# The first block of a two-block kernel reordered: first norm, first weight block, last split units, latent stage

### Which function is being tuned?

```python
def first_block(...):
    cos, sin = rope_tables(positions)
    h = x
    # layer 0
    h = h + short_conv_mixer(rms_norm(h, conv_norm_g), conv_w_in, conv_w, conv_w_out)
    h = h + swiglu_ffn(rms_norm(h, conv_ffn_norm_g), conv_ffn_w13, conv_ffn_w2)
    # layer 1
    k_nope, k_pe, v = shared_mla_kv(h, kv_norm_g, w_dkv, kv_latent_norm_g, w_ukv, cos, sin)
    h = h + mla_mixer(rms_norm(h, mla_norm_g), mla_w_dq, mla_q_norm_g, mla_w_uq, mla_w_o, k_nope, k_pe, v, cos, sin)
    h = h + swiglu_ffn(rms_norm(h, mla_ffn_norm_g), mla_ffn_w13, mla_ffn_w2)
    return rms_norm(h, final_norm_g)
# rms_norm(x, g) = x * rsqrt(mean(x*x) + 1e-6) * g
# short_conv_mixer: b, c, val = split(h @ w_in, 3); (b * conv3(c * val)) @ w_out
# swiglu_ffn: g, u = split(h @ w13, 2); (silu(g) * u) @ w2
# shared_mla_kv: ckv = rms_norm(h) @ w_dkv; c_lat = rms_norm(ckv[:256]); k_pe = rope(ckv[256:]); c_lat @ w_ukv
# mla_mixer: cq = rms_norm(h @ w_dq); q = cq @ w_uq; rope; causal attention; @ w_o
```

### What does the change do?

- At the start three separate semaphores replace one for three constant loads; the first weight block is split in two halves; VectorE writes zeros to `sg`, and TensorE multiplies them ten times before its first real matmul.
- The first norm: all three blocks of the first conv tile are multiplied before the norm's factor is needed; blocks 2 and 3 are split before the root, and the rotary angles are computed while VectorE waits for the root. The sines stay behind the root on ScalarE, with the split of block 4 between.
- conv_out: its first two blocks are multiplied together, each chunk of the input when it is ready, and no longer after all eight. Two `ada_piece` calls move from ffn1 to there.
- ffn1 and ffn2: the last split hidden unit gets buffers of its own (`lasth`, `lastl`), so it is split without a wait for the earlier matmuls; the last `ahead` moves behind the second residual add. Table loads for the root move earlier.
- latent: results 2 to 5 go to banks of `acc`, ScalarE copies them unscaled to `lat`, and the norm factor of the layer drops out of the latent norms through one more square (`eps_square`), which adds one matmul to each of the two sums. Splits and norm steps are reordered.
- attention: `ada_piece` calls come one head earlier, with one at i = 8; the last `ahead` moves into the residual adds.

```diff
+WARM = 10
...
-            return acc[:, 0, 0:T] if name == "qlat" else wk[:, 3, 0:T]
+            return acc[:, 2, 0:T] if name == "qlat" else wk[:, 3, 0:T]
+
+        def squares_of(name):
+            return NORMS[NORM_NO[name]][1] + (1 if name in ("kvlat", "qlat") else 0)
...
+            def first_features(blk):
+
+                for c in range(DC):
+                    if c == 0:
+                        pe.wait_ge(half_lo, 1)
+                    elif c == DC // 2:
+                        ready(blk)
+                    pe.wait_ge(normed, normed_before("conv") + c + 1)
+                    mm = three(wk[:, 0, 0:T], piece(wh, blk, c * P, c * P + P), piece(wl, blk, c * P, c * P + P),
+                               xh[:, c], xl[:, c], c == 0, c == DC - 1)
+                mm.then_inc(block_used, 1)
+
+            def conv_tile(c, blk):
                 wait(pe, gate_copied, c)
-                features(blk, 0, xh, xl, normed_before("conv") if first else None)
-                if first:
-                    pe.wait_ge(const_in, 16 * CONST_LOADS)
-                    norm_sums("conv")
+                features(blk, 0, xh, xl)
                 wait(pe, gated, c)
                 features(after(blk, 1), 1, xh, xl)
                 wait(pe, conved, c)
                 features(after(blk, 2), 2, xh, xl)
 
-            conv_tile(0, block_no(0), True)
+            pe.wait_ge(warm_ready, 1)
+            for k in range(WARM):
+                pe.matmul(wk[:, 3, 0:T], sg[:, 0:P], sg[:], start=True, stop=True)
+            first_features(block_no(0))
+            features(block_no(1), 1, xh, xl)
+            pe.wait_ge(ones_in, 16)
+            norm_sums("conv")
+            features(block_no(2), 2, xh, xl)
             with pe.Fori(1, DC) as c:
-                conv_tile(c, block_no(0, c), False)
+                conv_tile(c, block_no(0, c))
 
             def add_out(stage, ah, al, done, count, norm):
 
-                for c in range(DC):
+                blk = block_no(FIRST[stage])
+                two_features(blk, [blk[0] % RING, (blk[0] + 1) % RING], ah, al, count - DC, each=done)
+                for c in range(2, DC):
                     blk = block_no(FIRST[stage] + c)
-                    if c == 0:
-                        pe.wait_ge(done, count)
...
-                                   hidh[:], hidl[:], start and o % 2 == 0, stop, skip=True)
+                                   (lasth if stop else hidh)[:], (lastl if stop else hidl)[:], start and o % 2 == 0, stop,
+                                   skip=True)
...
-            two_features(lat0, [lat0[0] % RING, (lat0[0] + 1) % RING], xh, xl, base)
+            two_features(lat0, [0, 1], xh, xl, base)
+            features(after(lat0, 2), 0, xh, xl, to=acc)
             norm_sums("mla")
-            for k in range(2, 7):
-                blk = after(lat0, k)
-                wait(pe, lat_read, k - 2)
-                if k == 4:
-                    norm_sums("kvlat")
-                    features(blk, blk[0] % RING, yh, yl, base + DC)
-                elif k < 4:
-                    features(blk, blk[0] % RING, xh, xl)
-                else:
-                    features(blk, blk[0] % RING, yh, yl)
+            features(after(lat0, 3), 1, xh, xl, to=acc)
+            features(after(lat0, 4), 2, yh, yl, base + DC, to=acc)
+            norm_sums("kvlat")
+            features(after(lat0, 5), 3, yh, yl, to=acc)
+            features(after(lat0, 6), 2, yh, yl)
 
             pe.wait_ge(normed, normed_before("kvlat") + KC)
             for k in range(4):
                 blk = block_no(FIRST["ukv"] + k)
                 if k < 2:
-                    pe.wait_ge(lat_read, 6 + k)
+                    pe.wait_ge(lat_read, 2 if k == 0 else 5)
...
+            sc_e.dma_start(gv[:], gains).then_inc(gains_in, 16)
+            sc_e.dma_start(cst[:, 0:P], consts[:, 0:P]).then_inc(ones_in, 16)
+            sc_e.dma_start(pos_i[:], positions.partition_broadcast(P)).then_inc(pos_in, 16)
             nc.scalar.preload_act_table(ACT.Sqrt)
-            sc_e.wait_ge(const_in, 16 * CONST_LOADS)
+            sc_e.wait_ge(gains_in, 16)
             for c in range(DC):
                 sc_e.wait_ge(x_landed[c // 4], 16)
                 nc.scalar.activation(xh[:, c], h[:, c], ACT.Copy, scale=gain("conv", c)).then_inc(normed_hi, 1)
                 if c == 3:
-                    hi(block_no(0))
+                    sc_e.wait_ge(raw_in[0], 16)
+                    nc.scalar.activation(wh[:, 0, 0:512], raw[:, 0, 0:512], ACT.Copy).then_inc(half_hi, 1)
+                    nc.scalar.activation(wh[:, 0, 512:], raw[:, 0, 512:], ACT.Copy).then_inc(hi_ready, 1)
             hi(block_no(1))
             for c in range(DC):
                 square("conv", c, h)
             sc_e.dma_start(cst[:, P:], consts[:, P:]).then_inc(more_const_in, 16)
             sc_e.wait_ge(set_up, 6)
+            ahead(block_no(0))
+            ahead(block_no(1))
             late_root("conv")
...
+            ahead(block_no(2))
             nc.scalar.activation(csilu[:], gv[:, GAIN["c"]:GAIN["c"] + DC], ACT.Silu).then_inc(csilu_ready, 1)
-
             sc_e.wait_ge(angles, 1)
...
-                nc.scalar.preload_act_table(ACT.Sqrt)
+                if norm_name == "ffn1":
+                    nc.scalar.preload_act_table(ACT.Sqrt)
...
+                split_hid(FT - 1, 0, lasth)
+                nc.scalar.preload_act_table(ACT.Sqrt)
                 ahead(last)
...
             ahead(lat0)
-            nc.scalar.preload_act_table(ACT.Sqrt)
             for c in range(DC):
                 square("mla", c, h)
+            ahead(after(lat0, 1))
 
             def mla_hi(c):
 
                 nc.scalar.activation(yh[:, c], h[:, c], ACT.Copy, scale=gain("mla", c)).then_inc(normed_hi, 1)
+
+            def keep(k, to):
+
+                used(after(lat0, k))
+                nc.scalar.activation(lat[:, to], lat_bank[k], ACT.Copy).then_inc(lat_read, 1)
+
+            def latent_squares(name, src, read):
+
+                n = NORMS[NORM_NO[name]][1]
+                wait(sc_e, normed, normed_before(name))
+                for c in range(n):
+                    sc_e.wait_ge(lat_read, read + c + 1)
+                    nc.scalar.activation(sq[:, c], src[:, c], ACT.Square).then_inc(squares, 1)
+
+            def eps_square(name):
+
+                n = NORMS[NORM_NO[name]][1]
+                sc_e.wait_ge(rooted, NORM_NO["mla"] + 1)
+                nc.scalar.activation(sq[:, n], sd[:], ACT.Square, scale=float(np.sqrt(n * EPS))).then_inc(squares, 1)
+
+            def latent_root(name):
+
+                n = NORMS[NORM_NO[name]][1]
+                sc_e.wait_ge(summed, NORM_NO[name] + 1)
+                nc.scalar.activation(sg[:], norm_bank(name), ACT.Sqrt, bias=cols[:, 2:3], scale=1.0 / (n * P)
+                                     ).then_inc(rooted, 1)
+
+            def latent_hi(name, off):
+
+                for c in range(NORMS[NORM_NO[name]][1]):
+                    sc_e.wait_ge(scaled, scaled_before(name) + c + 1)
+                    nc.scalar.activation(lath[:, off + c], sq[:, c], ACT.Copy).then_inc(normed_hi, 1)
 
             for c in range(4):
                 mla_hi(c)
-            ahead(after(lat0, 1))
+            ahead(after(lat0, 2))
+            for c in range(4, DC):
+                mla_hi(c)
+            keep(0, 0)
+            keep(1, 1)
             late_root("mla")
+            ahead(after(lat0, 3))
+            latent_squares("kvlat", lat, 0)
+            eps_square("kvlat")
             sc_e.wait_ge(gs_squared, 1)
             nc.scalar.activation(gs[:], gsq[:], ACT.Sqrt).then_inc(gs_ready, 1)
-            for c in range(4, DC):
-                mla_hi(c)
-            for k in range(2, 7):
-                ahead(after(lat0, k))
-                if k == 3:
-                    norm("kvlat", lat, lat_read, 0, splits=[(lath, 0, None)])
+            ahead(after(lat0, 4))
+            latent_root("kvlat")
+            keep(4, KC)
+            ahead(after(lat0, 5))
+            latent_hi("kvlat", 0)
+            ahead(after(lat0, 6))
+            keep(5, KC + 1)
+            keep(6, KC + 2)
             ukv0 = block_no(FIRST["ukv"])
+            latent_squares("qlat", lat[:, KC:], 2)
+            eps_square("qlat")
             ahead(ukv0)
-            nc.scalar.preload_act_table(ACT.Sqrt)
-            for c in range(QC):
-                square("qlat", c, lat[:, KC:], lat_read, 4)
+            latent_root("qlat")
             ahead(after(ukv0, 1))
-            late_root("qlat")
             ahead(after(ukv0, 2))
-            for c in range(QC):
-                sc_e.wait_ge(scaled, scaled_before("qlat") + c + 1)
-                nc.scalar.activation(lath[:, KC + c], sq[:, c], ACT.Copy).then_inc(normed_hi, 1)
+            latent_hi("qlat", KC)
             ahead(after(ukv0, 3))
...
+                if i == HEADS:
+                    nc.scalar.preload_act_table(ACT.Sqrt)
...
```

(155 more changed lines are left out.)

54 lines of the change are left out of this document (16 added, 38 removed).

### What does the profiler show before the change?

The page is one execution under the profiler, slowest core; times in us unless marked ns, Lnnn a source line. Parts: engine busy times, 40 slices in busy tenths (PEclk is TensorE's granted clock), DMA queues, the critical chain, the costliest instruction groups (busy, mean ns, idle before and its releaser), DMA issues.

```text
span 1691.4 us, 38201 instructions
## 1 busy us (share of the span) xinstructions
PE 1624.1 (96%) x13514; PEld 1589.8 (94%) x13514; DVE 1334.0 (79%) x2152; ACT 870.1 (51%) x1382; POOL 94.4 (6%) x180
## 2 busy tenths in 40 slices
PE   5999999899999999999999999989999999999997
PEld 5999999787999998989999999989999999999997
DVE  4767777886777768677778999978989688888886
ACT  4445444654544457576565444545555554555543
POOL 0000000000000000000000000000000111112120
PEclk9999999999999989999999999999999999999999
DMA  5546777445577845434445667655454677777773
GB/s 183 177 172 224 260 257 253 150 149 175 182 258 256 258 178 175 148 130 138 170 164 199 227 211 227 230 173 168 158 170 157 213 241 242 239 243 242 239 243 121
DMA packets 107467, 338.05 MB, mean 200 GB/s; under 512 B 13296, under 2 KB 29680, under 8 KB 107024
## 3 DMA queue, kind: packets, MB, share of 16 engines
q1 hardware_dynamic: 75600, 275.81, 48.9%
q0 software_dynamic: 13232, 44.19, 8.7%
q10 hardware_dynamic: 18576, 17.28, 3.0%
HBM read 319.79 MB, written 17.43 MB: 199 GB/s over the span
## 4 chain that ended last, share of the span: by engine, by line
PE 81%; DVE 13%; ACT 3%; issue 2%; DMA 1%; ACTq 0%; DVEq 0%; SPq 0%
PE wk L485 14%; PE wk L487 14%; PE wk L486 14%; PE acc L487 10%; PE acc L486 10%; PE acc L485 10%; DVE wl L1509 4%; PE acc L992 3%; ACT wh L1046 1%; PE wk L537 1%; PE wk L694 1%; DVE idx L2156 1%; DVE idx L2160 1%; PE acc L581 1%; DVE eq L2212 1%
## 5 line engine op out<-in xcount | busy, mean ns | idle before, releaser
L1046 ACT ACTIVATE wh<-raw 128x1024 fp32r<-128x1024 f32 x522 | 552.1, 1060 | 485.1 <-PE acc L487 243.9
L1509 DVE TENSOR_TENSOR wl<-raw,wh 128x1024 fp32r<-128x1024 f32 x522 | 638.0, 1224 | 177.3 <-ACT wh L1046 173.1
L485 PE MATMUL wk<-xh,wh 128*128 128x256 f32 x2248 | 640.1, 285 | 29.8 <-DVE wl L1509 26.5
L486 PE MATMUL wk<-xl,wh 128*128 128x256 f32 x2248 | 628.3, 280 | 0.0
L487 PE MATMUL wk<-xh,wl 128*128 128x256 f32 x2248 | 628.1, 279 | 0.0
L485 PEld LDWEIGHTS wk<-xh,wh 128*128 128x128 f32 x2248 | 426.3, 190 | 35.3 <-DVE wl L1509 29.5
L486 PEld LDWEIGHTS wk<-xl,wh 128*128 128x128 f32 x2248 | 427.6, 190 | 0.2
L487 PEld LDWEIGHTS wk<-xh,wl 128*128 128x128 f32 x2248 | 426.4, 190 | 0.0
L485 PE MATMUL acc<-ph,wh 128*128 128x256 f32 x1024 | 282.7, 276 | 2.2 <-DVE pl L2276 2.2
L486 PE MATMUL acc<-pl,wh 128*128 128x256 f32 x1024 | 282.6, 276 | 0.0
L487 PE MATMUL acc<-ph,wl 128*128 128x256 f32 x1024 | 282.6, 276 | 0.0
(11 more groups left out here) (324 smaller groups left out, 2148.1 us busy)
## 6 DMA issues: line engine op xcount, KB each, us to landing
raw<-stream SPq DMA_DIRECT2D x522, 512.0 KB, 4.1
ada_w<-ada POOLq DMA_DIRECT2D x48, 512.0 KB, 4.9
put_off<-acts ACTq DMA_DIRECT2D x125, 128.0 KB, 3.1
acts<-put_off POOLq DMA_DIRECT2D x125, 128.0 KB, 3.1
bias<-band_bias POOLq DMA_DIRECT2D x1, 1536.0 KB, 6.8
h<-x_in SPq DMA_DIRECT2D x2, 512.0 KB, 6.3
sk<-sub_keys POOLq DMA_DIRECT2D x1, 1024.0 KB, 9.4
out<-sq SPq DMA_DIRECT2D x1, 1024.0 KB, 3.9
```

The lines of the kernel that those rows point to most:

```text
L485: pe.matmul(out_ap, a_hi, b_hi, start=start, stop=False, skip_group_check=skip)
L486: pe.matmul(out_ap, a_hi, b_lo, start=False, stop=False, skip_group_check=skip)
L1046: nc.scalar.activation(wh[:, blk[0] % RING], raw[:, blk[0] % RING], ACT.Copy).then_inc(hi_ready, 1)
L1509: v.tensor_tensor(wl[:, s], raw[:, s], wh[:, s].bitcast(F32), ALU.subtract).then_inc(lo_ready, 1)
```

### How fast was the old version?

| | |
|---|---|
| time, median of 3 runs (range) | 1692.45 us (1691.16 to 1692.99) |
| time of the profiled execution | 1693.08 us |
| its span | 1691.4 us |
| mean granted TensorE clock | 0.99 of full |
| PE matmul | 1624.1 us busy (96%), 13514 matmuls |
| PE weight load | 1589.8 us (94%) |
| VectorE (DVE) | 1334.0 us (79%) |
| ScalarE (ACT) | 870.1 us (51%) |
| GpSimd (POOL) | 94.4 us (6%) |
| DMA | 338.05 MB, mean 200 GB/s |
| chain that ended last | PE 81%, DVE 13%, ACT 3%, issue 2%, DMA 1% |

### What was predicted before the run?

TensorE, busy for 96% of the span, was taken to bound the kernel. Gains of 10.5 + 3.5 + 5 + 1.3 + 1.9 + 1.3 = 23.5 us took 1692.45 to 1669 us, between 1662 and 1677.

### What happened to the run time?

Faster: a run takes 1.5% less time than it did.

In the first comparison the changed kernel took 1674.44 us (median of 4 runs, 1666.58 to 1681.53), the kernel before 1692.72 us (4 runs, 1691.16 to 1701.79): a ratio of 0.9854 with a 95% interval of 0.9807 to 0.9900, so 18.3 us less by the medians. The four times of the changed kernel fall into two pairs, 1666.58 and 1667.75, and 1681.13 and 1681.53. The profiled execution is one of the longer pair (1681.53 us, span 1679.8 us).

The account below looks back on a forecast made before the run.

Parts of the forecast that it names:

- The start, 10.5 us: First norm and first conv blocks: TensorE begins near 10 instead of 13.6 us, fourth block near 25, a gain of 10.5 us.
- conv_out, 3.5 us: At conv_out TensorE idles 3.6 us at mean clock 0.89; two blocks together cover the last chunk, gaining 3.5 with the clock.
- The latent stage with the last hidden unit ahead of it, 5 us: Latent stage and just before: of 7.6 us idle, 5 gained, after 0.9 for two more sums and some new wait.
- Attention and the ends, 1.9 + 1.3 us, and 1.3 at the end of ffn2: Moved pieces give 1.9 us, ends and tables 1.3, and the second of the last hidden units 1.3 more.
- The second block, 0: Second block: no term in the sum; nearly all the change touches was said to lie in the first block.
- The strongest way to be slower: Conv and latent stages: reordered splits arrive late, TensorE waits, its clock falls, ending at 1698 us; chance of slower 0.03.

### Why the prediction came out as it did

The main cause of the measured outcome is that TensorE, which was busy for 96% of the span, lost less time to waits and to the half clock in the first block: about 20 us, half of it at the start. A kernel with only the new start had every product from the fourth block to the end of attention at least 10.1 us earlier than the kernel before, and its median was 9.1 us lower (1687.1 against 1696.2 us). With the whole change the start of the first block's last feed-forward came 20.2 us earlier in one profiled execution, and 23.9 us in another. The medians differ by 18.3 us in one comparison (1674.4 against 1692.7) and by 28.2 in the other (1668.0 against 1696.2). In the traces, stages that the change doesn't touch take up to 14 us more or less from one execution to the next, which is enough for that; the executions without a trace can't be looked into.

So the mechanism forecast for the first block was right, and the total came out partly by luck. I had forecast 1669 us, between 1662 and 1677. Of eight executions of the changed kernel five lie in that range and three above it, at 1681 to 1684 us, and 1674.4 is only the middle between 1667.75 and 1681.13, where none lies.

- *The start, 10.5 us.* Right: the fourth block came 11.7 us earlier, and 10.6 us of lead were left at the end of conv_in, after a new wait of 0.54 us for the split of the sixth block. The first activation went from 9.64 to 6.17 us and the first product from 13.60 to 9.17, where I had said near 10. Multiplying the third block ahead of the norm's factor, with the angles in the wait for it, brought the fourth block to 23.80 us, where I had said near 25; the wait there was 1.34 us, not 3. Putting only the angles back behind the factor made that wait 3.94 us, moved the fourth block 2.64 us, and brought back 3.4 us of half clock. The ten products of zeros ahead of the first real one were not counted as a term, and without them the fourth block came 0.47 us later: the waits absorbed most of what the slower products cost.
- *conv_out, 3.5 us.* Right: the lead went from 10.6 to 13.8 us, and stayed at 10.5 in the kernel with only the new start. The wait for the last chunk (3.6 us) became one of 1.7 us for the split of the second block, and the clock no longer fell.
- *The latent stage with the last hidden unit ahead of it, 5 us.* The sum was right: from the end of conv_out to the end of ukv the lead grew by 4.7 us (13.8 to 18.5), 1.1 of it at the last hidden unit. With the latent stage alone put back, the stretch from the first latent blocks to the end of ukv took 43.3 us, against 41.0 and 40.8 with the new stage and 44.6 before: the stage itself gives 2.3 to 2.5 us. The other 1.3 go, by argument, to the table load of 1.28 us moved out of it; that wasn't tried alone.
- *Attention and the ends, 1.9 + 1.3 us, and 1.3 at the end of ffn2.* The lead rose by 3.0 us over attention and by 1.2 over ffn2, near the forecast. The wait for `pr` didn't go whole (1.9 us fell to 0.8), but the wait of 0.8 us for `yl` behind it went too, and the one for `xl` behind attention fell from 1.1 to 0.4. What failed is the unsaid step that the clock stays as it was: in the profiled execution a longer stretch of half clock took back 1.3 us behind attention and 1.6 behind ffn2, and these 2.9 us are most of what the 19.8 us at the beginning of the second block lack to 23.5. The windows show it, for the kernel before and then the change:

```profile
426.00:441.00 15.00, 15.00 (x107) 14.58 (x106) 9.06 (x12) 7.68 (x10) 0.00 (x0) 0.89 0.33 107
610.00:632.00 22.00, 22.00 (x140) 21.58 (x139) 11.48 (x27) 10.11 (x20) 1.58 (x3) 0.77 0.37 140
```

```profile
405.00:420.00 15.00, 15.00 (x94) 14.64 (x93) 7.82 (x10) 5.87 (x8) 0.00 (x0) 0.77 0.34 107
590.00:612.00 22.00, 22.00 (x128) 21.62 (x128) 10.75 (x25) 8.88 (x18) 1.57 (x3) 0.69 0.37 133
```

A mean of 0.89 over 15 us is 3.3 us at half clock, 0.77 is 6.9; at the second place it is 10.1 and 13.6 us. TensorE was never idle in these windows; before the clock fell it did the sums of squares and the small one-column products. The second execution of the same program kept the whole clock at the first place (window 400 to 420 us):

```profile
400.00:420.00 20.00, 20.00 (x160) 19.58 (x159) 14.18 (x21) 11.09 (x18) 0.00 (x0) 1.00 0.39 125
```

So this is no property of the change either. The Trainium skill, "TensorE: Matmul & The Clock Gate" (Part 1), says that the same kernel can run a varying number of its first products at the low clock from one execution to the next. These two executions differ in the same manner, though in the middle of the kernel.

- *The second block, 0.* Wrong in a single execution. In the profiled one the wide spacing (117.6 ns a product) in the last expert stage cost 13.6 us, and the stage ahead of it ran at the narrow one where the kernel before had the wide (1414 against 1383 products in 160 us, others among them), which gave most of the 5.4 us between 19.8 and 25.2. The two short runs of the first comparison, near 1667 us, lie where the lead at the start of the last expert stage would put them: 1692.5 - 25.2 = 1667.3. They left no trace, so this isn't shown.
- *The strongest way to be slower* (late splits, a wait at each stage, and the clock falling behind it) didn't come about: the new waits are of 0.5 to 1.7 us each, and the clock stayed whole from the first real product to 405 us.

What stays open: what sets the spacing. It isn't the program, since one program had both in the same stage (2550 and 2649 products in 300 us). In none of the eight traces does it change inside an unbroken row of products. In conv_in it does change within the stage, each time behind a stall: in the change at 47.0 us, where one step took 170 ns among steps of 113 and those behind it 118; in the kernel before at 57.5 us behind a step of 165 ns, and in the second execution of the change at 71.9, behind steps of 174 and 221 ns. Other such stalls left it as it was, and a break of 0.24 us behind every 72 products of the last expert stage left every trip at the narrow one. So a stall is where it can change, not a reason that it must.

No run put back conv_out, the last hidden units or the order in attention alone. What they gave is read from where the lead grows, and from the waits that are gone there.

### What carries over to other kernels?

Where one engine is busy for 96% of the time, a change can be priced from its waits and from the windows with a low clock, and such a price holds per stage: follow the same instruction through two traces and read the lead stage by stage, before reading the total. A term is booked with what stands behind it: a wait absorbed most of what the warmed clock would have given, and moved work (the angles) is free only while it ends about when the awaited result comes. If the times of one program come in groups, look for a stage that the change doesn't touch and count its instructions in a fixed window; a median of four runs can sit between the groups.

### What did the runs show of the hardware?

Rows of 128x256 products had two steady spacings at the whole granted clock: 113.2 ns (2650 in 300 us) and 117.6 ns (2550 in 300 us). In eight traces no unbroken row went from one to the other; in conv_in it happened behind stalls (steps of 165 ns and more). In both, TensorE was never idle, and the change and its repeat differ in nothing but the execution. Of eight profiled executions of the seven kernels here, one had the wide spacing in the last expert stage, and five had it in ffn2. The Trainium skill, "TensorE: Matmul & The Clock Gate" ("Wait — 56ns, not 53.3ns?"), gives N / 2.4 GHz + about 2.5 ns from start to start once warm, for matmuls back to back. For 256 columns that makes an estimate of 109.2 ns. The products here each have a weight load of their own, and at 113.2 and 117.6 ns both spacings are longer; the measurement decides.
